# Mixture-of-experts encoder layer: final-norm squares and roots moved into the last expert, gain loads moved behind the weight loads, waits and order at the start of the expert phase changed

**Trace summary.** How to read it: one execution, slowest core, us unless ns; L and a number is a source line. 1 busy time by engine, 2 the same in 40 slices (tenths; PEclk the granted TensorE clock), 3 DMA queues, 4 the chain that set the end, 5 groups by cost and what they waited for, 6 DMA issues and landing times. The chain is left out here.

```text
span 2229.0 us, 42209 instructions
## 1 busy us (share of the span) xinstructions
PE 2109.4 (95%) x17446; PEld 1722.4 (77%) x17446; DVE 1333.6 (60%) x1540; ACT 932.9 (42%) x1324; POOL 587.5 (26%) x580
## 2 busy tenths in 40 slices
PE   6999999999999998888888999889999999999996
PEld 5887888999999997677764666777777777777774
DVE  7555411125575657745548558866666667676675
ACT  4666411001111107721245443256655666556664
POOL 1000000002578655934336222101111112111111
PEclk9999999999999999998889999999999999999998
DMA  3233422239888868968864442458888878878787
GB/s 135 76 108 113 141 87 107 77 95 257 223 225 235 207 167 247 279 178 228 239 222 168 137 155 68 190 189 297 301 304 309 302 281 313 310 292 314 282 298 275
DMA packets 269488, 469.81 MB, mean 211 GB/s; under 512 B 152272, under 2 KB 194896, under 8 KB 242192
## 3 DMA queue, kind: packets, MB, share of 16 engines
q1 hardware_dynamic: 187760, 396.02, 52.2%
q0 software_dynamic: 15296, 48.32, 7.4%
q10 hardware_dynamic: 66272, 23.21, 4.4%
HBM read 363.90 MB, written 107.49 MB: 211 GB/s over the span
## 5 line engine op out<-in xcount | busy, mean ns | idle before, releaser
L78 DVE TENSOR_TENSOR ex_w_rest<-weights,ex_w_rounded 128x2048 fp32r<-128x2048 f32 x154 | 347.1, 2288 | 119.3 <-ACT ex_w_rounded L2983 119.3
L2983 ACT CAST ex_w_rounded<-weights 128x2048 fp32r<-128x2048 f32 x154 | 287.1, 1907 | 12.9 <-PEq L48 12.4
L2878 PE MATMUL ex_s_acc<-ex_w_rounded,ex_xt 128*128 128x512 f32 x1024 | 289.3, 396 | 2.7 <-DVE ex_w_rest L78 2.1
L2878 PEld LDWEIGHTS ex_s_acc<-ex_w_rounded,ex_xt 128*128 128x128 f32 x1024 | 188.9, 189 | 52.9 <-issue 13.6
L85 PE MATMUL ch_wide<-normed,ch_w_rounded 128*128 128x512 f32 x384 | 154.4, 402 | 6.3 <-DVE ch_w_rest L78 4.6
L2878 PE MATMUL ex_s_acc<-ex_w_rest,ex_xt 128*128 128x512 f32 x512 | 158.9, 392 | 0.0
L85 PE MATMUL ch_wide<-normed,ch_w_rest 128*128 128x512 f32 x384 | 152.7, 398 | 0.0
L85 PE MATMUL ch_wide<-normed_rest,ch_w_rounded 128*128 128x512 f32 x384 | 152.5, 397 | 0.0
L2832 POOL DMA_INDIRECT ex_xs<-hn,rt_sample_idx x16 | 21.6, 1351 | 480.8 <-PE ex_s_acc L2923 454.0
L2878 PE MATMUL ex_y_acc<-ex_w_rounded,ex_ht 128*128 128x512 f32 x512 | 147.7, 399 | 0.7 <-DVE ex_ht L78 0.7
L85 PE MATMUL tk_acc<-tk_w_rounded_first,normed 128*128 128x336 f32 x400 | 127.7, 319 | 1.6 <-PEq L48 1.6
(11 more groups left out here) (426 smaller groups left out, 4658.4 us busy)
## 6 DMA issues: line engine op xcount, KB each, us to landing
weights<-in_w_expert SPq DMA_DIRECT2D x154, 1024.0 KB, 9.0
ex_weights<-in_w_expert SPq DMA_DIRECT2D x38, 1024.0 KB, 9.0
tk_w<-in_w_tok SPq DMA_DIRECT2D x10, 1344.0 KB, 7.3
ch_w<-in_w_ch SPq DMA_DIRECT2D x24, 512.0 KB, 4.5
sc_rows<-rows SPq DMA_DIRECT2D x40, 256.0 KB, 5.3
sc_qk<-qkv_ch SPq DMA_DIRECT2D x40, 256.0 KB, 6.2
laq<-sc_laq ACTq DMA_DIRECT2D x80, 128.0 KB, 3.4
dl_kv<-qkv_tok SPq DMA_DIRECT2D x40, 256.0 KB, 4.1
```

Source lines behind the costliest of these rows:

```text
L78: return dve.tensor_tensor(out, whole, rounded.bitcast(F32), ALU.subtract)
L2878: mm = pe.matmul(banks[:, b], x[:, k, x_part], w[:, i % SPLIT, kk, 512 * b:512 * b + 512], start=(k == 0 and x_part == 0 and w is w_hi), s ...
L2983: act.copy(w_hi[:, i % SPLIT], raw(i)).then_inc(w_rounded, 1)
```

**Starting point.**

| what | value |
| --- | --- |
| time, median of 3 runs | 2232.37 us (2230.62 to 2234.16) |
| profiled execution: its time, its span | 2230.62 us, 2229.0 us |
| TensorE busy (PE) | 2109.4 us, 95% |
| VectorE busy | 1333.6 us, 60% |
| ScalarE busy | 932.9 us, 42% |
| mean granted TensorE clock | 0.976 of full speed |
| first matmul of the experts, start | 1461.87 us |
| first of the last expert's transposes of its second hidden half, start | 2191.39 us |
| last matmul of the last expert, start | 2207.28 us |

**Computes.**

```python
def expert_choice_ffn(hn, w_router, w_gate, w_up, w_down):
    bn, s, d = hn.shape
    t = bn * s
    cap = (CAPACITY_FACTOR * t) // N_EXPERTS          # 128 sample rows, 32 prompt rows
    xt = hn.reshape(t, d)
    aff = jax.nn.softmax(jnp.einsum('td,de->te', xt, w_router), axis=-1)
    gate, idx = lax.top_k(aff.T, cap)
    xe = xt[idx]
    hdn = jax.nn.silu(jnp.einsum('ecd,edf->ecf', xe, w_gate)) * jnp.einsum('ecd,edf->ecf', xe, w_up)
    ye = jnp.einsum('ecf,efd->ecd', hdn, w_down) * gate[..., None]
    y = jnp.zeros_like(xt).at[idx.reshape(-1)].add(ye.reshape(-1, d))
    return y.reshape(bn, s, d)

# x = x + token_mixer(rmsnorm(x, norm_mix), ...)
# x = x + expert_choice_ffn(rmsnorm(x, norm_ffn), ...)       16 experts
# return rmsnorm(x, norm_final)
```

**Modification.**

- The sync engine no longer waits for the first gathers before it loads weight pieces 8 and 9 of the first expert.
- The loads of the final norm's gain (one broadcast of 128 x 1024 and four of 32 x 256) move from the middle of the loop over weight pieces to behind its end, ahead of the x2 loads.
- At the start, ScalarE's rounding and VectorE's rest of the first rows go ahead of those of the second weight piece.
- In the last expert, ScalarE takes squares of tiles 0 and 1 after its piece step 6, 2 and 3 after step 7, 4 and 5 after step 10, 6 to 9 after step 11; before, it took square 0 between the two silus of step 8, 1 to 3 after step 8 and the others after the loop. The roots of pairs 0 and 1 follow step 9, that of pair 2 goes ahead of the squares of step 11.
- VectorE takes the inverses of pairs 0 and 1 after steps 8 and 9, and their scalings after steps 9 and 10.

```diff
--- before.py
+++ after.py
@@ -2731,6 +2731,7 @@
 LAST_E = EXPERTS - 1
 FINAL_SLOTS = NT // 2
 FINAL_FIRST = 2
+FINAL_SQUARES = {6: (0, 1), 7: (2, 3), 10: (4, 5), 11: (6, 7, 8, 9)}
 
 
 def phase_experts(nc, io, dr, ident, held, w_loaded, routing, y):
@@ -2803,18 +2804,15 @@
         with nc.Block() as block:
             @block.sync
             def _(sp):
-                sp.wait_ge(gathered, 16)
-                sp.wait_ge(prompt_gathered, 16)
                 for i in range(HELD, NP * EXPERTS):
                     if i >= PLACES:
                         sp.wait_ge(used, i - PLACES + 1)
                     sp.dma_start(place(i), io["w_expert"][i // NP, i % NP]).then_inc(w_in[i % PLACES], 16)
-                    if i == at(LAST_E - 2, 0):
-                        sp.wait_ge(xp_turned, GANGS)
-                        sp.dma_start(fgain[:], io["norm_final"].partition_broadcast(P)).then_inc(fn_gain_in, 16)
-                        for q in range(QUARTERS):
-                            sp.dma_start(quarter_gain[q * CAP_P:(q + 1) * CAP_P], io["norm_final"][:, q * QUARTER:(q + 1) * QUARTER].partition_broadcast(CAP_P)).then_inc(fn_gain_in, 16)
-
+
+                sp.wait_ge(xp_turned, GANGS)
+                sp.dma_start(fgain[:], io["norm_final"].partition_broadcast(P)).then_inc(fn_gain_in, 16)
+                for q in range(QUARTERS):
+                    sp.dma_start(quarter_gain[q * CAP_P:(q + 1) * CAP_P], io["norm_final"][:, q * QUARTER:(q + 1) * QUARTER].partition_broadcast(CAP_P)).then_inc(fn_gain_in, 16)
                 sp.wait_ge(scattered, 32 * LAST_E)
                 for k in range(FINAL_SLOTS):
                     sp.wait_ge(used, NP * EXPERTS - PLACES + k + 1)
@@ -2996,8 +2994,6 @@
                         act.wait_ge(h_s, 2 * e + f)
                         act.wait_ge(h_p, 2 * e + f)
                     act.activation(sg[:], hidden(f, 0), ACT.Silu).then_inc(silu_s, 1)
-                    if (e, f) == (LAST_E, 1):
-                        final_square(0)
                     act.wait_ge(used, at(e, HALF_TILES * (f + 1)))
                     act.activation(sgp[:], p_acc[:, f, 0], ACT.Silu).then_inc(silu_p, 1)
 
@@ -3030,8 +3026,8 @@
                     act.activation(ss[:, 2, NT + n:NT + n + 1], ss[:, 1, NT + n:NT + n + 1], ACT.Sqrt).then_inc(rows_rstd, 1)
 
                 round_weights(0)
+                round_x(0)
                 round_weights(1)
-                round_x(0)
                 take_prompt(0)
                 for i in range(2, AHEAD):
                     round_weights(i)
@@ -3048,15 +3044,16 @@
                         if n == 10 and e + 1 < EXPERTS:
                             round_x(e + 1)
                         round_weights(at(e, n) + AHEAD)
-                        if e == LAST_E and n == 8:
-                            for t in (1, 2, 3):
+                        if e == LAST_E and n == 11:
+                            final_root(2)
+                        if e == LAST_E:
+                            for t in FINAL_SQUARES.get(n, ()):
                                 final_square(t)
-                for k in range(2):
-                    final_root(k)
-                for k in range(2, FINAL_SLOTS):
-                    final_square(H * k)
-                    final_square(H * k + 1)
-                    final_root(k)
+                        if e == LAST_E and n == 9:
+                            final_root(0)
+                            final_root(1)
+                final_root(3)
+                final_root(4)
                 act.wait_ge(fn_sumsq, NT)
                 act.wait_ge(yp_added, 1)
                 act.activation(squares[:, 0:QUARTER], yp[:], ACT.Square, accum_out=ss[:, 0, NT + 1:NT + 2]).then_inc(yp_squared, 1)
@@ -3121,8 +3118,8 @@
 
                 dve.tensor_reduce(fold[:], ident.rearrange("p (q j) -> p j q", q=QUARTERS), AX.X, ALU.add).then_inc(fn_folded, 1)
                 split_weights(0)
+                rest_x(0)
                 split_weights(1)
-                rest_x(0)
                 take_prompt(0)
                 for i in range(2, AHEAD):
                     split_weights(i)
@@ -3137,11 +3134,10 @@
                         if n == 10 and e + 1 < EXPERTS:
                             rest_x(e + 1)
                         split_weights(at(e, n) + AHEAD)
-                        if e == LAST_E and n == 8:
-                            final_inverse(0)
-                            final_inverse(1)
-                final_scale(0)
-                final_scale(1)
+                        if e == LAST_E and n in (8, 9):
+                            final_inverse(n - 8)
+                        if e == LAST_E and n in (9, 10):
+                            final_scale(n - 9)
                 final_inverse(2)
                 final_scale(2)
                 final_inverse(3)
```

**After the run.** New time over old: 1.0058, so slower.

The changed kernel takes 2248.22 us (median of 10 runs, 2238.26 to 2250.37). The kernel before, in the same session, takes 2232.57 us. The ratio of the two, taken over all 37 executions of the changed kernel on record (median 2246.18 us) and not over these ten alone, is 1.0058, with a 95% interval from 1.0044 to 1.0072, so the change costs 10 to 16 us. The profiled execution has a span of 2242.5 us against 2229.0 us.

A forecast was written before the change was run, and what follows sets the result against it. The prediction took TensorE's path to set the time, held up by ScalarE's fixed-order queue in the last expert and by the first gather: 2232.4 + 5 + 2 = 2239.4 us, range 2232.5 to 2245.

The forecast's parts named there:

- The last expert: In the last expert, squares ahead of the second silu delay ScalarE, then TensorE; the slip reaches the end: about 5 us.
- where the squares start: ScalarE, last expert: second row load lands 2189 to 2191, gain loads add 1 to 2 us; squares 2 and 3 start near 2192.
- its way to be no slower: Last expert: row loads land within 4.9 us, squares fit ScalarE's gaps, giving 2231 us; faster 0.04, within 0.2% 0.24.
- How much of the silu's delay TensorE feels: Last expert: silu slips from 2187.9 to about 2194.5; transposes had waited 2.9 us longer, so TensorE slips by nearly 4.
- The gain loads: Sync queue, last expert: moved gain loads, 0.6 MB in five issues, go ahead of the row loads and cost 1 to 2 us.
- The start: Start of the expert phase: two weight loads run beside the first gather, about 2 us straight on TensorE's path.
- The swap of cast and rest: Start of the phase: the swapped cast and split save nothing, since they wait for the first gather.
- What the moved norm work saved: End of the kernel: early scalings save about 1 us if loads land early; the last scalings still follow the last expert's additions.
- the case of no loss: Last expert: row loads land within the 4.9 us minimum and squares run in ScalarE's gaps, giving 2231 us.

**Why the prediction had the right direction and too small a size.**

The main cause of the 12 us is the place of four squares of the final norm. They were put into ScalarE's stream ahead of the silu of the last expert's second half, and the rows that they square were still on their way. ScalarE waited 7.4 us for the first of these loads, TensorE 7.5 us for the silu. With only these four squares moved behind the silu, the stretch from the last expert's first prompt silu to the end fell from 61.0 to 54.6 us; it was 52.75 before the change. The other part is the start of the phase: with only the sync engine's two waits taken from the kernel before, the phase became 3.6 us longer.

- **The direction and the two causes were right.** The prediction named the squares ahead of the silu, the gain loads ahead of the row loads, and the first gather beside two weight loads. Each was found in the trace, and each was undone or done alone.
- **The last expert: 5 us forecast, 8.3 measured.** The step that failed is where the squares start. The prediction put only the second row load in their way and left the first out of the sum; it had squares 2 and 3 start near 2192 us and the silu follow at 2194.5. In the trace of the kernel before, the first row load took 10.7 us to land and the second 13.7 (issue, KB, us to landing, one load at a time):

```profile
weights<-x SPq DMA_DIRECT2D x1, 1024.0 KB, 10.7
...
weights<-x SPq DMA_DIRECT2D x1, 1024.0 KB, 13.7
```

Issued at 2177.29, the first landed at 2188.0 there, when the silu had already started (2187.91): ScalarE's idle time ahead of the silu was no time in which any square could run. In the changed kernel the first load was issued 2.5 us later after the last expert's first prompt silu and took 11.56 us. The work ahead of the silu, two squares, a weight cast and two more squares, stands wholly behind that landing and takes 6.2 us. With the 5.2 us taken off by which the changed run was late there, squares 2 and 3 start at 2195.4 us and the silu comes at 2197.6. The least landing of the five, 4.9 us, by which the prediction priced its way to be no slower, belongs to the third load, issued when the first two had landed.
- **How much of the silu's delay TensorE feels: all but 2.9 us forecast, all but 2.1 measured.** The prediction took the whole 2.9 us from the silu's end to TensorE's transposes as free. VectorE's product of 0.69 us stands between the two; in the changed kernel the transposes began 0.78 us after the silu's end. So the silu, 9.7 us late, made TensorE 7.6 us late, where nearly 4 was forecast.
- **The clock behind the stall was left out.** Behind its idle 7.5 us TensorE worked at a granted clock of 0.50, the 1.2 GHz level, and twelve matmuls took 4.83 us instead of about 2.75. With the transposes ahead of them this made 2.5 us more. Of it 1.0 us came back at once, as TensorE no longer waited 0.7 us for VectorE in the middle of the down products. So 7.6 and 2.5 us more, 1.0 and 0.9 us less (the last is told below) make the 8.3 before rounding. The Trainium skill ("TensorE: Matmul & The Clock Gate", "Part 1: The HAM clock gate") says that the array falls to 1.2 GHz when it has been idle and needs sustained work to return to 2.4 GHz; by that rule the trace agrees, with 0.50 in the 5 us behind the stall and 1.00 ahead of it.
- **The gain loads: 1 to 2 us forecast, 3.3 measured.** With them back in the middle of the weight loop, the first square came 11.8 us after the last expert's first prompt silu instead of 15.1. The forecast named 0.6 MB in five issues. The issues alone held the sync queue from 2182.31 to 2185.02 us, 2.7 us, and the first row load behind them took 0.8 us longer to land.
- **The start: 2 us forecast, 3.7 measured.** The prediction took the 6.7 us that later gathers take beside weight loads, against 4.4 on an empty queue, so 2.3 us. Here the two loads were issued ahead of the gather, the first by 0.8 us, and its rows reached TensorE 3.5 us later. The first matmul was 5.0 us late, 1.5 of which was the clock; with dummy matmuls up to the gather that 1.5 us was won back, but only 0.4 us of it was left in the last expert. The Trainium skill ("DMA: Bandwidth & Descriptors", "Queues, rings and completion order") says that each DMA engine takes turns between the queues that have work, packet by packet. That bears on the gather's 3.5 us, since both queues had work at once; which packets went first isn't shown.
- **The swap of cast and rest: nothing forecast, nothing measured.** With the waits back and the swap kept, the stretch from the start of the phase to the last expert was 723.17 us, against 723.21 before.
- **What the moved norm work saved: about 1 us forecast in the case of no loss, 0.9 measured.** From the start of the last expert's last matmuls to the end it is 20.8 to 20.9 us in all five kernels with the new order of the last expert and 21.7 to 21.8 in all three with the old one. It came from the squares and not from the scalings, to which the forecast gave it. In the kernel before, VectorE waited for those of the last two tiles:

```profile
2210.01 0.17 DVE L3102 TENSOR_SCALAR fn_ss<-fn_ss 128x2 f32<-128x2 f32 x1 [0.80 <-ACT ex_xs L3022]
```

In the changed kernel they were done by then. With the squares behind the silu and the other moves kept, these 0.9 us were more than lost again: the stretch from the last expert's first prompt silu to the end was still 1.8 us longer than before.

The costs do not add up one by one. In the last expert, late gain loads with the old order cost 1.0 us, the new order with the old gain loads 4.9, both together 8.3 (one trace each). A late load costs little until work that TensorE needs is put behind it.

**What to carry to other kernels.**

Before work is moved ahead in an engine's stream, look up when its input lands, not how long the engine is free: 7.4 us of waiting here came from putting squares whose rows were not there yet into what looked like a gap of ScalarE, and everything behind them in the stream waited too. Size such a wait by the load that the first moved instruction needs, with all that is queued ahead of it, issues included. A wait that seems idle can hold transfers back from a more urgent one: the two waits of the sync engine kept 2 MB, which ScalarE first cast 32 us after the start of the phase, out of the way of a gather that TensorE stood waiting for.

**What the runs showed of the hardware.**

Executions moved by many microseconds with no change in the code run up to there: the expert phase began between 1445.33 and 1461.27 us in eight profiles whose code ahead of it is the same. The stretch behind it, from the start to the last expert, was the same to 0.04 us in the two kernels that have the waits. So a difference of 3.6 us, which timed medians could hardly show (1.0018, interval from 1.0000 to 1.0036), can be read from two traces, if one counts from a common event.

Waits of one length were not followed by the same clock. At one place, behind about 2.05 us of waiting for a weight piece, four matmuls took 1.91 us in the kernel before and in the changed kernel with longer dummies, at a granted clock of 0.52 and 0.53 over some 3 us, and 1.09 us in the changed kernel, at 1.00. First the kernel before, then the changed one:

```profile
1470.56 0.79 PE L2878 MATMUL ex_s_acc<-ex_w_rounded,ex_xt 128*128 128x512 f32 x2 [2.06 <-DVE ex_w_rest L78]
...
1472.00 1.91 PE L2878 MATMUL ex_s_acc<-ex_w_rounded,ex_xt 128*128 128x512 f32 x4
```

```profile
1477.33 0.74 PE L2876 MATMUL ex_s_acc<-ex_w_rounded,ex_xt 128*128 128x512 f32 x2 [2.04 <-DVE ex_w_rest L78]
...
1478.38 1.09 PE L2876 MATMUL ex_s_acc<-ex_w_rounded,ex_xt 128*128 128x512 f32 x4
```

So what a wait costs TensorE is not known from its length alone. The cause of the difference was not tested.
